# Moving the low part of the gated units from GpSimd to VectorE in a four-layer trunk kernel

## Chip, core and metric

The kernel runs on one core of one Trainium2 chip. The metric is the device time of one execution in microseconds (us). Before the change it is 3089.18 us, the median of 3 runs (3087.67 to 3090.58).

## What is computed

The reference is a trunk of four layers over 528 positions (16 learned ones and 512 of the input) of width 1024. Each layer has a token mixer and then a gated feed-forward part. Only the feed-forward part matters here:

```
def conv_glu_ffn(a, w_up, conv_w, conv_b, w_down):
    u = a @ w_up
    u = lax.conv_general_dilated(
        u, conv_w[:, None, :].astype(u.dtype), window_strides=(1,),
        padding=[(CONV_WIDTH - 1, 0)], dimension_numbers=("NWC", "WIO", "NWC"),
        feature_group_count=u.shape[-1]) + conv_b.astype(u.dtype)
    gate, val = jnp.split(u, 2, axis=-1)
    return (jax.nn.silu(gate) * val) @ w_down
```

It is `h = h + conv_glu_ffn(rms_norm(h, g), ...)`, with 2816 gated units (22 blocks of 128), a causal convolution of three taps on each unit, all in float32.

## The kernel before

**Split products.** TensorE multiplies operands that were rounded to a short format, so each float32 operand is kept as two parts: a high part (the rounded value) and a low part (value minus high part). A product is three matmuls: high by high, high by low, low by high (`project`, L226 to L238). This holds for weights and for activations.

**Weights.** They come as a stream of units of 128x1024 elements. SyncE loads a unit into `raw` (a ring of 4), ScalarE copies it rounded into `wr[..., 0]` (`round_unit`, L205), and GpSimd subtracts to make `wr[..., 1]` (`split_unit`, L213). Both work three units ahead of TensorE. A unit's place in the ring is free again when TensorE is done with it.

**The up loop** of a feed-forward part has 11 iterations in each of the four layers. An iteration makes two blocks of gated units (j = 0, 1), each from two tiles of 48 matmuls: the gate (s = 0) and the value (s = 1). In an iteration the tiles are numbered q = 2j + s, from 0 to 3. The order on each engine is that of the code:

- TensorE: four tiles, each after its weight unit is split (`lo_ready`) and its PSUM tile is free (`tile_free`, 4 tiles in a ring).
- VectorE, for each tile: L453 reads PSUM and scales into `ub`; L456, L459 and L462 are the three taps into `scr[:, s]`. After each second tile L468 multiplies silu of the gate by the value into `scr[:, 3]`: these are the "hidden" units. VectorE then goes on to the next L453.
- ScalarE: in each of four steps it first rounds a weight unit (L205), then either takes silu of the gate (L499, after L462 of an even tile) or copies `scr[:, 3]` into the high part of `hid` (L502, "hi", after L468).
- GpSimd: in each of four steps it splits a weight unit (L213); after steps 1 and 3 it waits for "hi" and subtracts it from `scr[:, 3]` into the low part of `hid` (L537, "lo").

`Order` objects count semaphore steps in a fixed sequence: `up_dve` for VectorE, `up_act` for ScalarE, `up_pool` for GpSimd's two "lo". L467 makes VectorE wait until the former "lo" has read `scr[:, 3]` before L468 writes over it.

**The down stage** follows: 24 weight units, three to an output tile, the contraction over `hid`. TensorE starts on it while VectorE is still in the last iteration of the up loop; only the last two blocks of `hid` are waited for one by one (`late`, L426). VectorE adds each output tile to `h` (L482, in the last layer L479). In the first three feed-forward parts the compiler put two loads of ScalarE's function tables into each iteration, one ahead of the rounding in step 0 and one ahead of the first silu; in the last part there are none.

Of the kernel before, what the change touches and what calls it, by code (L numbers as in the profile page):

```python
# [20 lines left out]
F32 = mybir.dt.float32  # L21
F32R = mybir.dt.float32r
ALU = mybir.AluOpType
# [29 lines left out]
KT = FFN // P  # L53
# [53 lines left out]
def trunk(nc, a, stages):  # L107
# [7 lines left out]
    with ctx:  # L115
        def sem(name):
            return ctx.enter_context(nc.semaphore(name))
# [3 lines left out]
        def sb(name, shape, dt=F32, at=None):  # L121

            size = 4
            for n in shape[1:]:
                size *= n
            size += -size % 32
            if at is None:
                at = place[0]
                place[0] += size
            return nc.alloc_sbuf_tensor_at(name, shape, dt, offset=at)  # L130
# [6 lines left out]
        hid = sb("hid", [P, KT, 2, T], F32R)  # L137
# [4 lines left out]
        scr = sb("scr", [P, 4, T])  # L142
# [28 lines left out]
        tail_hi = Order(sem("tail_hi"), ["hi"])  # L171
        tail_square = Order(sem("tail_square"), ["square"])
        tail_low = Order(sem("tail_low"), ["lo"])
        up_dve = Order(sem("up_dve"), [n for j in range(2) for n in
                                       [(n, j, s) for s in range(2) for n in ("tap0", "tap1", "conv")] + [("hidden", j)]])
        up_act = Order(sem("up_act"), [(n, j) for j in range(2) for n in ("silu", "hi")])
        up_pool = Order(sem("up_pool"), [("lo", j) for j in range(2)], start=1)
        pads = sem("pads")
        out_written = sem("out_written")
        def tile(g):  # L180
# [59 lines left out]
        def split_tiles(t, ks):  # L240
            return [(t[:, k, 0], t[:, k, 1]) for k in ks]
# [164 lines left out]
        def ffn_pe(pe, n, layer, u0, g0, last):  # L406
            x = split_tiles(xs, range(DT))
            ug, gg = u0, g0 + 1

            def up(s, i):  # L410
                pe.wait_ge(lo_ready, ug + s + 1 + i * 4)
                pe.wait_ge(tile_free, gg + s - 3 + i * 4)
                project(pe, tile(gg + s), (ug + s) % RING, 0, x, True, True, unit_done)

            first_tiles_pe(pe, n, u0, g0)
            for s in range(2, 4):
                up(s, 0)
            with pe.Fori(1, KT // 2) as i:
                for s in range(4):
                    up(s, i)  # L420
            ug, gg = u0 + 2 * KT, gg + 2 * KT


            end = (layer + 1) * (KT // 2) - 1
            pe.wait_ge(up_pool.sem, up_pool.done(("lo", 1), end - 1))
            late = {KT - 2 + j: (up_pool.sem, up_pool.done(("lo", j), end)) for j in range(2)}  # L426
            with pe.Fori(0, DT // 4) as i:
                for m in range(4):
                    pe.wait_ge(tile_free, gg + m - 3 + i * 4)
                    k0 = 0  # L430
                    for j, nb in enumerate(DOWN):
                        u = ug + 3 * m + j
                        pe.wait_ge(lo_ready, u + 1 + i * 12)
                        x, before = split_tiles(hid, range(k0, k0 + nb)), {k - k0: w for k, w in late.items()}
                        if last:
                            project_real(pe, flat(gg + m), u % RING, x, j == 0, j == 2, unit_done, before)
                        else:
                            project(pe, tile(gg + m), u % RING, 0, x, j == 0, j == 2, unit_done, before)
                        k0 += nb

        def ffn_dve(dve, n, layer, u0, g0, last):
            norm_dve(dve, n, g0)
            gg = g0 + 1
            R = layer * (KT // 2)
            dve.wait_ge(convp_landed, 16 * (layer + 1))
            dve.wait_ge(pads, 1)
            with dve.Fori(0, KT // 2) as i:
                for j in range(2):
                    for s in range(2):
                        q = 2 * j + s  # L450
                        cp = lambda c, q=q: convp[:, bass.ds(q + 4 * i, 1), c]
                        dve.wait_ge(unit_done, u0 + q + 1 + i * 4)
                        dve.tensor_tensor(halves(ub[:, s, 2:]), tile(gg + q), halves(rstd[:]), ALU.mult)\  # L453
                           .then_inc(tile_free, 1)
                        dve.wait_ge(tile_free, gg + q + 1 + i * 4)
                        dve.tensor_scalar(scr[:, s], ub[:, s, 2:], cp(2), cp(3), ALU.mult, ALU.add)\  # L456
                           .then_inc(up_dve.sem, up_dve.one(("tap0", j, s)))
                        dve.wait_ge(up_dve.sem, up_dve.done(("tap0", j, s), R + i))
                        dve.scalar_tensor_tensor(scr[:, s], ub[:, s, 1:T + 1], cp(1), scr[:, s], ALU.mult, ALU.add)\  # L459
                           .then_inc(up_dve.sem, up_dve.one(("tap1", j, s)))  # L460
                        dve.wait_ge(up_dve.sem, up_dve.done(("tap1", j, s), R + i))
                        dve.scalar_tensor_tensor(scr[:, s], ub[:, s, 0:T], cp(0), scr[:, s], ALU.mult, ALU.add)\  # L462
                           .then_inc(up_dve.sem, up_dve.one(("conv", j, s)))
                    dve.wait_ge(up_dve.sem, up_dve.done(("conv", j, 1), R + i))
                    dve.wait_ge(up_act.sem, up_act.done(("silu", j), R + i))

                    dve.wait_ge(up_pool.sem, up_pool.done(("lo", j), R + i) - 1)  # L467
                    dve.tensor_tensor(scr[:, 3], scr[:, 2], scr[:, 1], ALU.mult)\  # L468
                       .then_inc(up_dve.sem, up_dve.one(("hidden", j)))
            ug, gg = u0 + 2 * KT, gg + 2 * KT  # L470
            setup = setup_of(n + 1)
            if setup:
                setup[2](dve)
            dve.wait_ge(up_pool.sem, up_pool.done(("lo", 1), R + KT // 2 - 1))
            def down(m, i):
                dve.wait_ge(unit_done, ug + 3 * m + 3 + i * 12)
                if last:
                    hm = h[:, m + 4 * i, META:T]
                    dve.tensor_tensor(hm, flat(gg + m)[:, 0:SEQ], hm, ALU.add).then_inc(tile_free, 1)  # L479
                else:  # L480
                    hm = h[:, m + 4 * i].rearrange("p (a b) -> p a b", a=2)
                    dve.tensor_tensor(hm, tile(gg + m), hm, ALU.add).then_inc(tile_free, 1)  # L482
                    dve.wait_ge(tile_free, gg + m + 1 + i * 4)
                    tail_low_(dve, n + 1, m, i)
                    tail_sum_(dve, n + 1, m, i)
            for m in range(DT):
                down(m, 0)
                if setup:
                    setup[3](dve, m)
# [35 lines left out]
                tail_square_(act, n + 1, m)  # L525

        def ffn_pool(pool, n, layer, u0, g0, last):
            R = layer * (KT // 2)
            with pool.Fori(0, KT // 2) as i:
                for s in range(4):  # L530
                    split_unit(pool, u0 + AHEAD + s, i, 4)
                    j = s // 2
                    if s % 2 == 1:
                        pool.wait_ge(up_act.sem, up_act.done(("hi", j), R + i))
                        lo = hid[:, bass.ds(i * 2 + j, 1), 1].rearrange("p a b -> p (a b)")
                        hi = hid[:, bass.ds(i * 2 + j, 1), 0].rearrange("p a b -> p (a b)")
                        pool.tensor_tensor(lo, scr[:, 3], hi.bitcast(F32), ALU.subtract)\  # L537
                            .then_inc(up_pool.sem, up_pool.one(("lo", j)))
            ug = u0 + 2 * KT
            if last:  # L540
                for u in range(ug + AHEAD, n_units):
                    split_unit(pool, u)
                return
            with pool.Fori(0, DT // 4) as i:
                for m in range(4):
                    for j in range(3):
                        split_unit(pool, ug + AHEAD + 3 * m + j, i, 12)
# [1804 lines left out]

        @block.gpsimd
        def _(pool):
            pool.sem_inc(up_pool.sem, 1)
            for u in range(3):
                split_unit(pool, u)
            for n, (kind, name, u0, g0) in enumerate(at):
                last = n == len(at) - 1 and not DEBUG
                if kind == "ffn":  # L2360
                    ffn_pool(pool, n, int(name[3]) - layer0, u0, g0, last)
                else:
                    mixer[n]["pool"](pool)
# [199 lines left out]
```

## Time and profile before

| what | value |
|---|---|
| median time of 3 runs | 3089.18 us |
| profiled execution: span (the one time that the profile has of it) | 3092.0 us |
| TensorE busy with matmuls | 2902.5 us (94%) |
| VectorE busy | 2051.3 us (66%) |
| ScalarE busy | 977.8 us (32%) |
| GpSimd busy | 1305.6 us (42%) |
| mean granted TensorE clock | 0.962 |
| "lo" on GpSimd (L537) | 88 of them, 134.8 us |
| weight splits on GpSimd (L213) | 422, 1089.7 us |

The busy shares are means over the whole execution, whose stages have different limits. The four up loops run from about 398.6 to 666.7, 1180.4 to 1446.2, 1826.0 to 2092.0 and 2712.8 to 2977.0 us: some 1064 us together.

### The profile page before, as it was taken

How to read it: one execution, taken by the hardware profiler on the slowest of the kernel's cores; microseconds unless marked ns; L12 is line 12 of the kernel's file. 1: busy time of each engine (PE TensorE's matmuls, PEld its weight loads, DVE VectorE, ACT ScalarE, POOL GpSimd, SP SyncE). 2: the span in 40 equal slices, each digit the busy share in tenths (PEclk: the TensorE clock that was granted, in tenths of full speed). 3: DMA queues.
4: the chain of work that ended last, by engine and by line, in shares of the span. 5: the costliest groups of instructions: out<-in, count | busy, mean ns of one | idle time of the engine just before them, and what ended most of it. 6: DMA issues, size and time to landing. Idle time of an engine off the chain costs nothing. (4 is left out here: it accounts for less than half of the span.)

```text
span 3092.0 us, 58993 instructions
## 1 busy us (share of the span) xinstructions
PE 2902.5 (94%) x23024; PEld 2730.1 (88%) x23024; DVE 2051.3 (66%) x2708; ACT 977.8 (32%) x1403; POOL 1305.6 (42%) x598
## 2 busy tenths in 40 slices
PE   7899999999899979999977999999999999999999
PEld 6676899999888879999867999999989889899987
DVE  7677388861577747888979578882324535688840
ACT  3232333332444423333146333333212122222221
POOL 3111245564222224555453345555434243356563
PEclk9788899999999989999978999999999999999999
DMA  4111122233211112323220222323322222123332
GB/s 137 28 34 34 51 74 87 84 104 98 77 54 54 54 49 75 88 81 91 87 72 2 63 77 87 88 83 115 113 84 82 76 90 69 48 75 88 88 109 82
DMA packets 66413, 234.54 MB, mean 76 GB/s; under 512 B 8144, under 2 KB 8912, under 8 KB 65776
## 3 DMA queue, kind: packets, MB, share of 16 engines
q1 hardware_dynamic: 63648, 225.70, 24.7%
q10 hardware_dynamic: 2640, 7.02, 0.7%
q8 instruction: 97, 1.59, 0.2%
q14 instruction: 28, 0.23, 0.0%
HBM read 230.60 MB, written 2.10 MB: 75 GB/s over the span
## 5 line engine op out<-in xcount | busy, mean ns | idle before, releaser
L235 PE MATMUL ps<-xs,wr 128*128 128x264 f32 x13056 | 1642.3, 287 | 46.3 <-POOL wr L213 35.2
L235 PEld LDWEIGHTS ps<-xs,wr 128*128 128x128 f32 x13056 | 1606.5, 190 | 77.1 <-issue 51.6
L213 POOL TENSOR_TENSOR wr<-raw,wr 128x1024 fp32r<-128x1024 f32 x422 | 1089.7, 2586 | 1356.7 <-ACT wr L205 1356.0
L235 PE MATMUL ps<-hid,wr 128*128 128x264 f32 x5472 | 675.5, 286 | 19.1 <-POOL wr L213 11.5
L235 PEld LDWEIGHTS ps<-hid,wr 128*128 128x128 f32 x5472 | 671.1, 191 | 22.4 <-POOL wr L213 13.4
L205 ACT ACTIVATE wr<-raw 128x1024 fp32r<-128x1024 f32 x422 | 441.0, 1050 | 423.8 <-PE ps L235 349.1
L462 DVE SCALAR_TENSOR_TENSOR scr<-ub,convp,scr 128x528 f32<-128x528 f32 x176 | 447.9, 2545 | 24.0 <-DVE scr L459 0.6
L459 DVE SCALAR_TENSOR_TENSOR scr<-ub,convp,scr 128x528 f32<-128x528 f32 x176 | 216.9, 1232 | 26.6 <-DVE scr L456 17.4
L537 POOL TENSOR_TENSOR hid<-scr,hid 128x528 f32 x88 | 134.8, 1532 | 222.7 <-ACT hid L502 222.7
L502 ACT ACTIVATE hid<-scr 128x528 f32 x88 | 56.8, 646 | 404.6 <-DVE scr L468 404.6
L499 ACT ACTIVATE scr<-scr 128x528 f32<-128x528 f32 x88 | 56.9, 646 | 337.0 <-DVE scr L462 337.0
L482 DVE TENSOR_TENSOR h<-ps,h 128x528 f32<-128x528 f32 x24 | 17.0, 708 | 193.5 <-PE ps L235 193.3
L456 DVE TENSOR_SCALAR scr<-ub,convp 128x528 f32<-128x528 f32 x176 | 109.8, 624 | 49.6 <-DVE ub L453 49.6
L222 PE MATMUL ps<-hid,wr 128*128 128x512 f32 x528 | 123.0, 394 | 1.6 <-POOL wr L213 1.6
L453 DVE TENSOR_TENSOR ub<-ps,rstd 128x528 f32<-128x528 f32 x176 | 123.0, 699 | 0.9 <-DVE rstd L324 0.9
L222 PEld LDWEIGHTS ps<-hid,wr 128*128 128x128 f32 x528 | 98.9, 188 | 25.4 <-POOL wr L213 2.9
L1258 ACT ACTIVATE work<-work 128x528 f32<-128x528 f32 (+2 forms) x120 | 57.6, 517 | 159.2 <-DVE work L1139 78.3
L350 ACT ACTIVATE xs<-h,gains 128x528 fp32r<-128x528 f32 x56 | 41.0, 736 | 156.6 <-DVE h L482 68.0
L366 DVE SCALAR_TENSOR_TENSOR xs<-h,gains,xs 128x528 fp32r<-128x528 f32 x56 | 67.8, 1218 | 25.1 <-ACT xs L350 23.9
L479 DVE TENSOR_TENSOR h<-ps,h 128x512 f32<-128x512 f32 x8 | 5.5, 691 | 107.0 <-PE ps L222 107.0
L468 DVE TENSOR_TENSOR scr<-scr 128x528 f32<-128x528 f32 x88 | 62.4, 709 | 17.5 <-DVE scr L462 14.7
L2097 DVE TENSOR_TENSOR work<-ps,rstd 128x528 f32<-128x528 f32 x32 | 22.3, 707 | 74.2 <-PE ps L235 73.3
(268 smaller groups left out, 2423.1 us busy)
## 6 DMA issues: line engine op xcount, KB each, us to landing
raw<-in_stream SPq DMA_DIRECT2D x422, 512.0 KB, 3.6
work<-in_ret_tab ACTq DMA_DIRECT2D x4, 1056.0 KB, 5.5
h<-in_h SPq DMA_DIRECT2D x8, 264.0 KB, 6.5
out<-h SPq DMA_DIRECT2D x8, 256.0 KB, 4.5
work<-in_s_b ACTq DMA_DIRECT2D x1, 512.0 KB, 3.6
work<-in_s_c ACTq DMA_DIRECT2D x1, 512.0 KB, 5.0
convp<-in_convp ACTq DMA_DIRECT2D x4, 88.0 KB, 2.5
work<-in_mla_tab ACTq DMA_DIRECT2D x1, 264.0 KB, 2.9
```

The costliest lines, as they stand in the source:

```text
L205: act.activation(wr[:, s, 0].rearrange("p a b -> p (a b)"), raw[:, s, :], ACT.Copy).then_inc(hi_ready, 1)
L213: pool.tensor_tensor(wr[:, s, 1].rearrange("p a b -> p (a b)"), raw[:, s, :], wr[:, s, 0].rearrange("p a b -> p (a b)").bitcast(F32), ALU. ...
L222: mm = pe.matmul(out[:, 0:SEQ], wr[:, slot, w, k], x[k][v][:, META:T], start=start and k == 0 and p == 0, stop=stop and k == len(x) - 1 an ...
L235: mm = pe.matmul(out[:, q], wr[:, slot, w, b0 + k], x[k][v][:, q * HALF:(q + 1) * HALF], start=start and k == 0 and p == 0, stop=stop and ...
L366: eng.scalar_tensor_tensor(xs[:, m + 4 * i, 1], h[:, m + 4 * i], gain_of(n, m, i), xs[:, m + 4 * i, 0].bitcast(F32), ALU.mult, ALU.subtrac ...
L453: dve.tensor_tensor(halves(ub[:, s, 2:]), tile(gg + q), halves(rstd[:]), ALU.mult)\
L456: dve.tensor_scalar(scr[:, s], ub[:, s, 2:], cp(2), cp(3), ALU.mult, ALU.add)\
L459: dve.scalar_tensor_tensor(scr[:, s], ub[:, s, 1:T + 1], cp(1), scr[:, s], ALU.mult, ALU.add)\
L462: dve.scalar_tensor_tensor(scr[:, s], ub[:, s, 0:T], cp(0), scr[:, s], ALU.mult, ALU.add)\
L468: dve.tensor_tensor(scr[:, 3], scr[:, 2], scr[:, 1], ALU.mult)\
L537: pool.tensor_tensor(lo, scr[:, 3], hi.bitcast(F32), ALU.subtract)\
L1258: act.activation(out, x, func, **kw).then_inc(o.sem, o.one(name))
```

## The change

VectorE takes over the two subtractions that form the low part of the gated units. That of j = 0 is put into its order right behind L453 of tile 2, that of j = 1 behind the second L468, at the end of the iteration. Both wait for ScalarE's "hi". GpSimd is left with the weight splits. The semaphore order `up_pool` goes away, with the wait at L467; TensorE and VectorE's own wait after the loop go by `up_dve`.

```
-        up_dve = Order(sem("up_dve"), [n for j in range(2) for n in
-                                       [(n, j, s) for s in range(2) for n in ("tap0", "tap1", "conv")] + [("hidden", j)]])
+        up_dve = Order(sem("up_dve"), [(n, 0, s) for s in range(2) for n in ("tap0", "tap1", "conv")] + [("hidden", 0), ("lo", 0)] +
+                       [(n, 1, s) for s in range(2) for n in ("tap0", "tap1", "conv")] + [("hidden", 1), ("lo", 1)])
-        up_pool = Order(sem("up_pool"), [("lo", j) for j in range(2)], start=1)
...
-            pe.wait_ge(up_pool.sem, up_pool.done(("lo", 1), end - 1))
-            late = {KT - 2 + j: (up_pool.sem, up_pool.done(("lo", j), end)) for j in range(2)}
+            pe.wait_ge(up_dve.sem, up_dve.done(("lo", 1), end - 1))
+            late = {KT - 2 + j: (up_dve.sem, up_dve.done(("lo", j), end)) for j in range(2)}
...
+            def low(j, i):
+
+                dve.wait_ge(up_act.sem, up_act.done(("hi", j), R + i))
+                lo = hid[:, bass.ds(i * 2 + j, 1), 1].rearrange("p a b -> p (a b)")
+                hi = hid[:, bass.ds(i * 2 + j, 1), 0].rearrange("p a b -> p (a b)")
+                dve.tensor_tensor(lo, scr[:, 3], hi.bitcast(F32), ALU.subtract).then_inc(up_dve.sem, up_dve.one(("lo", j)))
...
+                        if q == 2:
+                            low(0, i)
...
-                    dve.wait_ge(up_pool.sem, up_pool.done(("lo", j), R + i) - 1)
                     dve.tensor_tensor(scr[:, 3], scr[:, 2], scr[:, 1], ALU.mult)\
                        .then_inc(up_dve.sem, up_dve.one(("hidden", j)))
+                low(1, i)
...
-            dve.wait_ge(up_pool.sem, up_pool.done(("lo", 1), R + KT // 2 - 1))
+            dve.wait_ge(up_dve.sem, up_dve.done(("lo", 1), R + KT // 2 - 1))
...
                     split_unit(pool, u0 + AHEAD + s, i, 4)
-                    j = s // 2
-                    if s % 2 == 1:
-                        pool.wait_ge(up_act.sem, up_act.done(("hi", j), R + i))
-                        lo = hid[:, bass.ds(i * 2 + j, 1), 1].rearrange("p a b -> p (a b)")
-                        hi = hid[:, bass.ds(i * 2 + j, 1), 0].rearrange("p a b -> p (a b)")
-                        pool.tensor_tensor(lo, scr[:, 3], hi.bitcast(F32), ALU.subtract)\
-                            .then_inc(up_pool.sem, up_pool.one(("lo", j)))
...
-            pool.sem_inc(up_pool.sem, 1)
```

## Rows read from the trace of the kernel before

**Rows 1.** Busy time by engine in the first up loop: length, busy us, granted clock.

```profile
398.60:666.70 268.10, 258.94 (x2110) 255.27 (x2109) 239.02 (x198) 95.39 (x106) 145.96 (x64) 1.00 0.28 83
```

**Rows 2.** TensorE's waits in the first, second and last up loop: us, times, longest.

```profile
PE ps L235 <- POOL wr L213: 9.2, 10, 1.0
...
PE ps L235 <- POOL wr L213: 6.5, 18, 0.5
...
PE ps L235 <- POOL wr L213: 4.7, 17, 0.3
```

**Rows 3.** Timeline, one iteration of the first up loop: start, us, instruction.

```profile
542.92 0.71 DVE L468 TENSOR_TENSOR scr<-scr 128x528 f32<-128x528 f32 x1
543.55 0.70 DVE L453 TENSOR_TENSOR ub<-ps,rstd 128x528 f32<-128x528 f32 x1
543.77 0.65 ACT L502 ACTIVATE hid<-scr 128x528 f32 x1 [4.53 <-DVE scr L468]
...
544.52 0.55 DVE L456 TENSOR_SCALAR scr<-ub,convp 128x528 f32<-128x528 f32 x1 [0.26 <-DVE ub L453]
...
545.23 1.59 DVE L459 SCALAR_TENSOR_TENSOR scr<-ub,convp,scr 128x528 f32<-128x528 f32 x1 [0.16 <-DVE scr L456]
...
546.87 2.37 POOL L213 TENSOR_TENSOR wr<-raw,wr 128x1024 fp32r<-128x1024 f32 x1 [0.61 <-ACT wr L205]
546.96 2.85 DVE L462 SCALAR_TENSOR_TENSOR scr<-ub,convp,scr 128x528 f32<-128x528 f32 x1
...
555.12 0.71 DVE L468 TENSOR_TENSOR scr<-scr 128x528 f32<-128x528 f32 x1
...
555.97 0.64 ACT L502 ACTIVATE hid<-scr 128x528 f32 x1 [4.54 <-DVE scr L468]
556.52 1.04 ACT L205 ACTIVATE wr<-raw 128x1024 fp32r<-128x1024 f32 x1
556.83 1.68 DVE L456 TENSOR_SCALAR scr<-ub,convp 128x528 f32<-128x528 f32 x1 [0.38 <-DVE ub L453]
556.89 1.33 POOL L537 TENSOR_TENSOR hid<-scr,hid 128x528 f32 x1 [2.47 <-ACT hid L502]
558.18 2.58 POOL L213 TENSOR_TENSOR wr<-raw,wr 128x1024 fp32r<-128x1024 f32 x1
...
561.46 0.77 DVE L462 SCALAR_TENSOR_TENSOR scr<-ub,convp,scr 128x528 f32<-128x528 f32 x1
...
567.53 0.71 DVE L468 TENSOR_TENSOR scr<-scr 128x528 f32<-128x528 f32 x1
```

**Rows 4.** Timeline, the same marks in an iteration of the second up loop.

```profile
1262.64 0.71 DVE L468 TENSOR_TENSOR scr<-scr 128x528 f32<-128x528 f32 x1 [0.23 <-DVE scr L462]
...
1266.68 2.67 DVE L462 SCALAR_TENSOR_TENSOR scr<-ub,convp,scr 128x528 f32<-128x528 f32 x1
...
1274.74 0.71 DVE L468 TENSOR_TENSOR scr<-scr 128x528 f32<-128x528 f32 x1 [0.21 <-DVE scr L462]
...
1278.79 2.85 DVE L462 SCALAR_TENSOR_TENSOR scr<-ub,convp,scr 128x528 f32<-128x528 f32 x1
```

**Rows 5.** Timeline, the same marks in the last up loop.

```profile
2879.29 0.71 DVE L468 TENSOR_TENSOR scr<-scr 128x528 f32<-128x528 f32 x1 [0.21 <-DVE scr L462]
...
2883.34 2.68 DVE L462 SCALAR_TENSOR_TENSOR scr<-ub,convp,scr 128x528 f32<-128x528 f32 x1
```

**Rows 6.** Timeline, end of the first up loop and start of its down stage.

```profile
665.95 0.71 DVE L468 TENSOR_TENSOR scr<-scr 128x528 f32<-128x528 f32 x1
...
669.00 7.58 POOL L213 TENSOR_TENSOR wr<-raw,wr 128x1024 fp32r<-128x1024 f32 x3
...
671.45 3.78 PE L235 MATMUL ps<-hid,wr 128*128 128x264 f32 x29 [0.80 <-POOL wr L213]
```

**Rows 7.** Timeline of a down stage: VectorE waking after ScalarE.

```profile
704.34 0.74 ACT L350 ACTIVATE xs<-h,gains 128x528 fp32r<-128x528 f32 x1 [4.69 <-DVE h L482]
...
705.18 0.77 DVE L366 SCALAR_TENSOR_TENSOR xs<-h,gains,xs 128x528 fp32r<-128x528 f32 x1 [0.87 <-ACT xs L350]
```

More of the change, by code:

```diff
@@ L527, in ffn_pool @@
         def ffn_pool(pool, n, layer, u0, g0, last):
-            R = layer * (KT // 2)
             with pool.Fori(0, KT // 2) as i:
```

## The prediction, on record before the run

> **What bounds the kernel now.** I read the page first, where TensorE is busy for 94% of the span, and then asked for the stretches of the four up loops, because only they change. In the first loop TensorE is busy 258.94 of 268.10 us at a granted clock of 1.00 [rows 1], so it is nearly the limit, but not quite. Its waits there are for GpSimd's weight split: 9.2 us in the first loop, 6.5 in the second (the third repeats it), 4.7 in the last [rows 2]. These 9.2 + 6.5 + 6.5 + 4.7 = 26.9 us are all that could be won in the loops, as a faster loop would hit TensorE itself.
>
> The waits name GpSimd, but the timeline shows what GpSimd waits for. VectorE goes from one instruction to the next with gaps of 0.1 to 0.4 us, and what ends them is VectorE itself [rows 3]. ScalarE's silu and "hi" wait for VectorE, its weight roundings stand behind them in its queue, and the splits wait for the roundings. So VectorE's program sets the period: from 542.92 to 567.53, that is 24.61 us in the first loop, against 258.94 / 11 = 23.5 us of matmuls.
>
> Of these 24.61 us many are not VectorE's own work. L462 takes 0.77 us at 561.46 and 2.85 us at 546.96; in the second case a split began at 546.87 and ended at 549.24, and L462 ended 0.57 later. L456 takes 0.55 us or, with "lo" at 556.89 to 558.22, 1.68, and ends 0.29 after "lo" [rows 3]. The reader is to see that taps on VectorE and subtractions on GpSimd exclude each other: who asks second waits until the other has ended. It goes the other way as well: the split at 558.18 ran 2.58 us, ending 2.25 after L456 ended (558.51 to 560.76). So each iteration has six holds, by four splits and two "lo".
>
> **The change part by part.** Removed from GpSimd: two "lo" per iteration. In the first loop they hold L456 for 1.68 - 0.55 = 1.13 us and L459 for 1.59 - 0.77 = 0.82 us [rows 3]. Added to VectorE: two subtractions with the shape of L468, 0.71 us each [rows 3]. Those four numbers alone would make the period shorter. But the new instruction must wait for "hi", which itself waits for L468, so VectorE's queue stands still while ScalarE copies; behind it stand L456 of tile 2, and at the iteration's end all of the next tile 0. I therefore lay the new order out from the end of L468, called 0.
>
> The lag from the end of "hi" to VectorE's start isn't in the trace. The nearest rows: GpSimd's "lo", with the same two operands, starts 556.89 - 556.61 = 0.28 after "hi" [rows 3]; VectorE starts L366 0.10 after ScalarE's L350 [rows 7]. I take 0.28, since the new instruction computes the same addresses, and keep 0.10 as the lower end.
>
> *From the second L468 to the end of the next tile 0 (first three loops).* "hi" runs from 0.14 to 0.79, the low part from 1.07 to 1.78. L453 starts 0.63 after an L468 starts, so at 1.70; L456 0.97 later, at 2.67, until 3.22; L459 would start at 3.38 (0.71 after L456's start). The split is asked for at 546.87 - 543.63 = 3.24, which ScalarE's queue sets, not VectorE's; it comes first and ends at 5.61. L459 ends 0.57 later at 6.18, L462 (0.14 gap, 0.77) at 7.09. Before it was 549.81 - 543.63 = 6.18 [rows 3], and 1281.64 - 1275.45 = 6.19 in the second loop [rows 4]. So +0.91 us, ten times per loop. With a lag of 0.10, L459 starts at 3.20, ahead of the split, and ends at 3.97; the split ends 2.25 later, L462 at 6.79: +0.61.
>
> *The same stretch in the last loop*, without table loads: the rounding follows "hi" at once (556.52 against 555.97, for 1.04 us), so the split is asked for at about 1.8, before L456 at 2.67, and ends at 4.17. L456 ends at 4.46, L459 (0.16, 0.77) at 5.39, L462 at 6.30. Before: 2886.02 - 2880.00 = 6.02 [rows 5]. So +0.28 with either lag.
>
> *From the first L468 to the end of tile 2.* L453 runs while "hi" does; the low part runs from 1.07 to 1.78; L456 follows at 1.70 and ends at 2.25. The rounding ends at 557.56 - 555.83 = 1.73, so the split comes just behind L456 and ends at 4.50, L459 at 5.07, L462 at 5.98. Before: 562.23 - 555.83 = 6.40 in the first loop [rows 3], where "lo" and split held two taps in a row, and 1269.35 - 1263.35 = 6.00 in the others [rows 4]. So -0.42 and -0.02, eleven times per loop. With a lag of 0.10: -0.60 and -0.20. If the split wins this close race, the course is that of the last loop above, 6.30: -0.10 and +0.30.
>
> *The removed wait at L467.* In the last three loops L468 starts 0.21 to 0.23 after L462 [rows 4, 5]; in the first no such gap is shown (0.13 between other neighbours). If the third wait makes the difference, 0.09 x 22 x 3 = 5.9 us go; I take half, -3.0, and keep 0 and -5.9.
>
> *After the loop.* At 671.45, 4.79 after the last L468, TensorE gets a split that stood behind "lo" (669.00) [rows 6]. Now it starts behind its rounding, at about 1.8, and ends at 4.2. TensorE's own earlier work lasted until 671.45 - 0.80, which is 3.99. So -0.55 in each layer, -2.2 in all. The last low part is ready at 1.78, earlier than before, so the `late` waits cost nothing.
>
> *Sum.* First loop 10 x 0.91 - 11 x 0.42 = +4.5; second and third 10 x 0.91 - 11 x 0.02 = +8.9 each; last 10 x 0.28 - 11 x 0.02 = +2.6; together +24.9. With -2.2 and -3.0 it is +19.7: the span goes from 3092.0 to 3111.7. The median of the runs lies 2.8 us below that span, so the prediction is 3089.2 + 19.7 = 3109. TensorE has room: a period of some 25.1 against 23.5. Loads and TensorE's other waits move with the period and are hidden by it.
>
> *Bounds.* Lag 0.10 everywhere: -0.5 + 2 x 3.9 + 0.6 = +7.9, less 2.2 and 5.9: -0.2 us. Lag 0.28, the close race lost, the gap unchanged: 8.0 + 2 x 12.4 + 6.1 - 2.2 = +36.7 us.
>
> *A rule against this.* By rows the subtraction takes 1.33 us on GpSimd unhindered and should take 0.71 on VectorE, as L468 does [rows 3]. The Trainium skill's GPSIMD Engine Reference, section Engine selection, says that elementwise work belongs on VectorE, because GpSimd is about twice as slow with two inputs. The trace agrees with the ratio. By the rule alone, counting durations and not the wait for "hi", the sum would be -16 us (second rival), against +19.7 by the order laid out above.
>
> **The rivals.**
> 1. *The lag is short and the gains cancel the wait* (lower bound): 3083 to 3095, middle 3089. For it: 0.10 after L350 [rows 7]. Against: L366 there needs no address from the loop counter.
> 2. *Only the durations count.* The holds removed are 1.13 + 0.82 in the first loop and 0.82 + 0.82 (as L459) in the others, the work added 1.42: 11 x (0.53 + 3 x 0.22) + 2.2 = 15 to 16 us faster, 3073. It decides if "hi" is ready when VectorE asks, that is if ScalarE needed under 0.1 us after L468; "hi" starts 0.14 after and runs 0.65 [rows 3], so little speaks for it.
> 3. *The splits were the limit.* Freed of "lo", GpSimd splits earlier, and TensorE's waits vanish: -26.9, 3062. It decides if VectorE's period falls to 23.5. Against: splits wait for ScalarE, and it for VectorE.
> 4. *The close races fall badly* (upper bound): 3126. One mechanism, the split ahead of L456 in tile 2; the margin is 0.03 us or a little more.
>
> **How the numbers follow.** Forecast with sums between +7 and +30: 0.57. Rival 4: 0.14. Rival 1: 0.16. Rival 2: 0.06. Rival 3: 0.07. About 0.2%, some 6 us, is what a measurement tells from no change. So faster 0.13, same 0.16, slower 0.71. The range goes from the lower bound, 3088, to the upper, 3127; rivals 2 and 3 and a little beyond, under 2 in 10, are left out.
>
> **What would show it.** Right: no L537 on GpSimd; a subtraction on VectorE of 0.71 us, starting about 1.07 us after each L468 ends, with idle time released by ScalarE's L502; a period near 25.1 us in the first three loops and 24.4 in the last; in tile 0 of the first loops L459 held and L462 at 0.77; TensorE's waits for splits longer by the same amounts; 0.5 us less in the hole after each loop. Wrong: a low part that starts within 0.9 us of L468, tile-2 splits that begin before L456, L453 taking over 0.7 us beside a split, or a granted clock below 1.00 in a loop, where TensorE would become the limit.

## The result, and the profile after

The changed kernel takes 3102.78 us (median of 4 runs, 3101.79 to 3109.01) against 3088.43 us before (4 runs, 3085.59 to 3090.58): a ratio of 1.0043, with a 95% interval of 1.0023 to 1.0063, or 14 us (7 to 19) slower. A second measurement of the same kernel, below, gave 1.0097 (1.0069 to 1.0124).

The profiled execution has a span of 3101.8 us against 3092.0, but these two numbers mix two things. The parts that the change touches are the four up loops and the down stages behind them. From the start of the first L453 of each loop to the start of the last addition of its down stage they took 1538.0 us together before and 1559.9 after: +21.9 us. What lies outside took 1554.0 and 1541.9: -12.1 us, in code that the change doesn't touch. The view of stretches shows where most of it lies: the length of the stretch, the busy us of TensorE, its weight loads, VectorE, ScalarE and GpSimd, then the granted clock. First the stretch ahead of the first loop in the kernel before:

```profile
0.00:398.60 398.60, 352.75 (x2329) 290.91 (x2330) 259.03 (x591) 121.60 (x256) 81.30 (x38) 0.86 0.19 57
```

and then the same stretch and the first and second loop in the kernel after:

```profile
0.00:390.20 390.20, 339.79 (x2329) 282.54 (x2330) 259.33 (x591) 121.25 (x256) 82.04 (x38) 0.89 0.19 59
390.30:663.90 273.60, 260.99 (x2102) 255.25 (x2102) 234.69 (x219) 95.42 (x106) 114.15 (x43) 1.00 0.27 81
1175.30:1446.60 271.30, 261.47 (x2104) 255.65 (x2103) 231.79 (x218) 95.42 (x106) 116.99 (x43) 1.00 0.27 81
```

The first mixer ran with the clock at the higher level (2.4 GHz) for more of the time, a mean of 0.89 instead of 0.86, and was 8.4 us shorter. In the loops the clock is 1.00 in both, and the first loop went from 268.1 us [rows 1] to 273.6. The loops are the clean comparison.

The loops' new order, in the first loop (start, us, engine, line): the product is now L474, the low part on VectorE L451, and L453, L456, L459, L462 are L458, L463, L466, L469; the split is L212.

```profile
537.60 0.71 DVE L474 TENSOR_TENSOR scr<-scr 128x528 f32<-128x528 f32 x1
538.45 0.65 ACT L509 ACTIVATE hid<-scr 128x528 f32 x1 [4.43 <-DVE scr L474]
...
539.35 0.71 DVE L451 TENSOR_TENSOR hid<-scr,hid 128x528 f32 x1 [1.04 <-ACT hid L509]
539.97 0.70 DVE L458 TENSOR_TENSOR ub<-ps,rstd 128x528 f32<-128x528 f32 x1
...
540.93 0.55 DVE L463 TENSOR_SCALAR scr<-ub,convp 128x528 f32<-128x528 f32 x1 [0.26 <-DVE ub L458]
...
541.54 2.37 POOL L212 TENSOR_TENSOR wr<-raw,wr 128x1024 fp32r<-128x1024 f32 x1 [4.55 <-ACT wr L204]
541.64 2.84 DVE L466 SCALAR_TENSOR_TENSOR scr<-ub,convp,scr 128x528 f32<-128x528 f32 x1 [0.15 <-DVE scr L463]
...
544.62 0.77 DVE L469 SCALAR_TENSOR_TENSOR scr<-ub,convp,scr 128x528 f32<-128x528 f32 x1
...
550.61 0.71 DVE L474 TENSOR_TENSOR scr<-scr 128x528 f32<-128x528 f32 x1
...
552.46 0.71 DVE L451 TENSOR_TENSOR hid<-scr,hid 128x528 f32 x1 [0.53 <-ACT hid L509]
553.09 2.73 DVE L463 TENSOR_SCALAR scr<-ub,convp 128x528 f32<-128x528 f32 x1
553.13 2.39 POOL L212 TENSOR_TENSOR wr<-raw,wr 128x1024 fp32r<-128x1024 f32 x1 [3.12 <-ACT wr L204]
...
556.88 0.77 DVE L469 SCALAR_TENSOR_TENSOR scr<-ub,convp,scr 128x528 f32<-128x528 f32 x1
```

Against [rows 3] the reader is to see three things. At the end of the iteration VectorE stands idle for 1.04 us, released by ScalarE's copy: the new wait. The split of step 0 now meets L466, one tap earlier than before, and the last tap runs in 0.77. In tile 2 (from 550.61) the first tap and the split start within 0.04 us of each other. The tap's recorded start is the earlier one, and still the split goes first: L463 takes 2.73 instead of 0.55. In the second loop the tap is 0.13 us ahead, and it goes the other way:

```profile
1286.08 0.71 DVE L451 TENSOR_TENSOR hid<-scr,hid 128x528 f32 x1 [0.42 <-ACT hid L509]
1286.71 0.55 DVE L463 TENSOR_SCALAR scr<-ub,convp 128x528 f32<-128x528 f32 x1
1286.84 2.66 POOL L212 TENSOR_TENSOR wr<-raw,wr 128x1024 fp32r<-128x1024 f32 x1 [3.22 <-ACT wr L204]
1287.41 2.66 DVE L466 SCALAR_TENSOR_TENSOR scr<-ub,convp,scr 128x528 f32<-128x528 f32 x1 [0.15 <-DVE scr L463]
```

The two stretches of an iteration, between the starts of the products, in steady state:

```
                        loop 1   loop 2   loop 3   loop 4
first to second, before  12.41    12.11    12.11    12.11
                 after   12.25    11.95    12.33    11.95
second to first, before  12.20    12.30    12.30    12.13
                 after   13.01    13.11    13.10    12.35
first L453 to last product, before  267.28 265.13 265.15 263.38
                            after   273.58 271.32 275.50 263.99
```

TensorE's waits for splits grew in the first loop from 9.2 [rows 2] to 12.5 us, and in the second from 6.5 to 9.2:

```profile
PE ps L234 <- POOL wr L212: 12.5, 19, 1.1
...
PE ps L234 <- POOL wr L212: 9.2, 10, 0.9
```

In the third they grew from 6.4 to 14.1. In the last, whose waits the prediction had grow a little, they went from 4.7 to 3.7.

Behind the first loop the hole of 0.80 us [rows 6] shrank to 0.18, as the split (666.38) stands behind its rounding alone:

```profile
663.86 0.71 DVE L474 TENSOR_TENSOR scr<-scr 128x528 f32<-128x528 f32 x1
...
666.38 7.58 POOL L212 TENSOR_TENSOR wr<-raw,wr 128x1024 fp32r<-128x1024 f32 x3 [3.12 <-ACT wr L204]
...
668.83 3.40 PE L234 MATMUL ps<-hid,wr 128*128 128x264 f32 x26 [0.18 <-POOL wr L212]
```

### The profile page after: what moved, and what is told of

Same layout as the page of the kernel before. It is cut to its first block and busy times, and to the rows that moved or that the text cites. A ratio compares the mean times of both kernels' runs of the same rounds, so it can differ in the third digit from the quotient of the medians.

```text
span 3101.8 us, 58904 instructions
## 1 busy us (share of the span) xinstructions
PE 2894.4 (93%) x23024; PEld 2720.7 (88%) x23024; DVE 2036.3 (66%) x2796; ACT 977.4 (32%) x1403; POOL 1157.1 (37%) x510
## 5 line engine op out<-in xcount | busy, mean ns | idle before, releaser
L212 POOL TENSOR_TENSOR wr<-raw,wr 128x1024 fp32r<-128x1024 f32 x422 | 1073.9, 2548 | 1739.3 <-ACT wr L204 1738.6
L469 DVE SCALAR_TENSOR_TENSOR scr<-ub,convp,scr 128x528 f32<-128x528 f32 x176 | 302.9, 1721 | 24.8 <-DVE scr L466 0.6
L466 DVE SCALAR_TENSOR_TENSOR scr<-ub,convp,scr 128x528 f32<-128x528 f32 x176 | 237.6, 1350 | 26.6 <-DVE scr L463 21.8
L463 DVE TENSOR_SCALAR scr<-ub,convp 128x528 f32<-128x528 f32 x176 | 160.5, 912 | 35.4 <-DVE ub L458 35.4
L458 DVE TENSOR_TENSOR ub<-ps,rstd 128x528 f32<-128x528 f32 x176 | 123.2, 700 | 0.9 <-DVE rstd L323 0.9
L451 DVE TENSOR_TENSOR hid<-scr,hid 128x528 f32 x88 | 62.4, 709 | 66.8 <-ACT hid L509 66.8
L365 DVE SCALAR_TENSOR_TENSOR xs<-h,gains,xs 128x528 fp32r<-128x528 f32 x56 | 67.4, 1212 | 24.5 <-ACT xs L349 23.2
L340 DVE TENSOR_TENSOR sqsum<-sqsum,scr 128x528 f32<-128x528 f32 x64 | 65.9, 1029 | 8.3 <-ACT scr L357 6.4
```

Source lines behind the costliest of these rows:

```text
L212: pool.tensor_tensor(wr[:, s, 1].rearrange("p a b -> p (a b)"), raw[:, s, :], wr[:, s, 0].rearrange("p a b -> p (a b)").bitcast(F32), ALU. ...
L340: dve.tensor_tensor(sqsum[:], sqsum[:], scr[:, 2 + m % 2], ALU.add)\
L365: eng.scalar_tensor_tensor(xs[:, m + 4 * i, 1], h[:, m + 4 * i], gain_of(n, m, i), xs[:, m + 4 * i, 0].bitcast(F32), ALU.mult, ALU.subtrac ...
L451: dve.tensor_tensor(lo, scr[:, 3], hi.bitcast(F32), ALU.subtract).then_inc(up_dve.sem, up_dve.one(("lo", j)))
```

## The experiments

The last column is the time of loops and down stages in the trace, against the 1538.0 us of the kernel before; it repeated within 0.2 us where one kernel was profiled twice, while what lies outside went from 1539.6 to 1563.8 us over all kernels.

```
run               median   before   ratio (95% interval)      loops and down stages
the change        3102.78  3088.43  1.0043 (1.0023 - 1.0063)  1559.9  +21.9
change_again      3121.68  3090.20  1.0097 (1.0069 - 1.0124)  1560.1  +22.1
low0_only         3078.40  3088.38  0.9970 (0.9955 - 0.9985)  1532.2   -5.8
low1_only         3116.69  3088.38  1.0080 (1.0062 - 1.0097)  1570.5  +32.5
low1_no_wait      3084.13  3088.38  0.9985 (0.9971 - 0.9998)  1529.9   -8.1
third_wait        3117.94  3088.38  1.0094 (1.0074 - 1.0114)  1563.6  +25.6
half_splits       3030.91  3088.14  0.9812 (0.9796 - 0.9827)  1478.9  -59.1
peeled            3094.37  3088.14  1.0023 (1.0009 - 1.0037)  1542.8   +4.8
before_peeled     3074.32  3090.20  0.9946 (0.9927 - 0.9966)  1529.2   -8.8
low1_behind_453   3061.45  3088.81  0.9922 (0.9898 - 0.9946)  1513.6  -24.4
low0_behind_456   3101.16  3088.14  1.0038 (1.0025 - 1.0052)  1549.1  +11.1
low1_behind_456   3037.57  3088.14  0.9848 (0.9827 - 0.9869)  1486.0  -52.0
both_behind_456   3035.73  3088.81  0.9836 (0.9819 - 0.9852)  1484.1  -53.9
```

**Which half costs?** Each half of the change alone:

```
 low0_only:  if q == 2: low(0, i)        # on VectorE; "lo" of j = 1 stays on GpSimd
 low1_only:  low(1, i) after the loop over j   # on VectorE; "lo" of j = 0 stays on GpSimd
```

> Only the first low part of an iteration (j = 0) goes to VectorE, the second stays on GpSimd. Theory of the order (VectorE sets the period; the new instruction costs its wait for "hi" and its 0.71 us, and saves the hold by "lo"): only the stretch from the first product to the second changes, by -0.17 us in three loops and +0.21 in the third, as in the changed kernel; with 11 iterations each about -3 us, between -8 and +5 since the split and the first tap meet closely there. Theory of durations only: half of 14 us, so -7 us.

> Only the second low part (j = 1, at the end of the iteration) goes to VectorE, the first stays on GpSimd. Theory of the order: the stretch from the second product to the next first product keeps its +0.8 us in three loops and +0.2 in the last, ten times each: +26 us, less 2 us after the loops: about +24 us, more than the whole change. Theory of durations only: -7 us, less 2: -9 us.

The first half alone is faster, ratio 0.9970, with 5.8 us less in the loops; the second alone slower, 1.0080, with 32.5 us more. So the cost is at the end of the iteration, as the theory of the order has it, and the theory of durations, which gave a gain for both, falls. The second half cost 8 us more than expected: in low1_only the stretch between first and second product grew to 12.49 us in the second and last loop. There the gap ahead of tile 3's first tap was 0.38 us instead of 0.28, so that the second tap asked at the same moment as the split, and lost:

```profile
1298.76 0.56 DVE L464 TENSOR_SCALAR scr<-ub,convp 128x528 f32<-128x528 f32 x1 [0.38 <-DVE ub L461]
1299.47 2.96 DVE L467 SCALAR_TENSOR_TENSOR scr<-ub,convp,scr 128x528 f32<-128x528 f32 x1 [0.15 <-DVE scr L464]
1299.47 2.39 POOL L213 TENSOR_TENSOR wr<-raw,wr 128x1024 fp32r<-128x1024 f32 x1 [2.27 <-ACT wr L205]
```

**Is it the wait or the instruction?**

```
-                dve.wait_ge(up_act.sem, up_act.done(("hi", j), R + i))
+                (j == 1) dve.wait_ge(up_dve.sem, up_dve.done(("hidden", j), R + i))
-                dve.tensor_tensor(lo, scr[:, 3], hi.bitcast(F32), ALU.subtract)
+                (j == 1) dve.tensor_tensor(lo, scr[:, 3], rstd[:], ALU.subtract)
```

> The changed kernel, but the second low part subtracts another tile that is long ready (rstd), so that VectorE doesn't wait for ScalarE's "hi" there; TensorE waits for "hi" itself. It leaves out the true low part of every second block. Theory of the order: the low part starts about 0.2 us after the product instead of 1.07, the tap before the split's request is over before the split comes, and the last tap of tile 0 ends some 0.9 us earlier, ten times in three loops: -27 us against the changed kernel, -2 in the last loop, so about -14 us against the kernel before. If it is the instruction itself and the holds that cost, and not the wait: at most 5 us less than the changed kernel, so +9 to +14 us.

Against the change the loops and down stages lost 30.0 us (1559.9 to 1529.9), where 29 were expected; the ratio to the kernel before is 0.9985 (0.9971 to 0.9998). The same instruction with the same length, but without the wait, makes the kernel no slower than before. (Against the kernel before, the loops and down stages lose 8.1 us and not the 14 expected, because the change had cost them 21.9 and not 14.) The low part (L455) now starts 0.17 us after the product, both first taps are over before the split comes, and it holds the last tap, as it did before the change:

```profile
1289.66 0.71 DVE L478 TENSOR_TENSOR scr<-scr 128x528 f32<-128x528 f32 x1
...
1290.54 0.71 DVE L455 TENSOR_TENSOR hid<-scr,rstd 128x528 f32 x1 [0.17 <-DVE scr L478]
...
1293.60 2.38 POOL L212 TENSOR_TENSOR wr<-raw,wr 128x1024 fp32r<-128x1024 f32 x1 [4.63 <-ACT wr L204]
1293.74 2.80 DVE L473 SCALAR_TENSOR_TENSOR scr<-ub,convp,scr 128x528 f32<-128x528 f32 x1
```

**Do the holds set the period?**

```
-                    split_unit(pool, u0 + AHEAD + s, i, 4)
+                    split_unit(pool, u0 + AHEAD + s, i, 4, BLK * P // 2)   # columns 0 to 511 only
```

> The changed kernel, but in the up loops GpSimd splits only the first 512 of 1024 columns of each weight unit; it leaves out the low part of the other half of the weights there. Theory of the holds (VectorE's taps wait until a split has ended, and this sets the period): each of the four holds of an iteration gets about 1.2 us shorter, VectorE's iteration falls from about 25 to some 20 us, and TensorE becomes the limit, at 23.0 us as with both low parts behind the first tap: some -85 us against the changed kernel, -70 against the kernel before. If VectorE's own instructions and its wait for "hi" set the period, and the holds are only idle time passed on: as the changed kernel, +14 us.

With splits of 1.3 us the loops and down stages lose 81 us against the change (1559.9 to 1478.9; 85 were expected), and TensorE, the first busy time in the row of the second loop, has no idle time left:

```profile
1165.70:1411.80 246.10, 246.10 (x2043) 246.10 (x2043) 186.52 (x218) 95.36 (x106) 58.71 (x43) 1.00 0.30 90
```

VectorE now waits for TensorE (us, times, longest), which it did in no up loop before:

```profile
DVE ub L458 <- PE ps L234: 23.9, 27, 1.2
```

So shortening work on GpSimd, which is idle more than half of a loop, speeds up VectorE's program: the two hold each other. The holds themselves got shorter with the splits. In the same loop a held first tap takes 1.47 us where the change had 2.73, and ends 0.29 after the split as before:

```profile
1304.50 1.29 POOL L212 TENSOR_TENSOR wr<-raw,wr 128x512 fp32r<-128x512 f32 x1 [3.19 <-ACT wr L204]
1304.61 1.47 DVE L463 TENSOR_SCALAR scr<-ub,convp 128x528 f32<-128x528 f32 x1 [0.28 <-DVE ub L458]
```

By itself this run can't tell whether TensorE gained by shorter holds on VectorE or by splits that are simply ready sooner. The runs below can: with splits of full length, and VectorE's work only put in another order, TensorE becomes the limit as well.

**What was the wait at L467 worth?**

```
                     dve.wait_ge(up_act.sem, up_act.done(("silu", j), R + i))
+                    dve.wait_ge(up_dve.sem, up_dve.done(("conv", j, 0), R + i))
```

> The changed kernel with a third wait put back ahead of the product (on a step of VectorE's own that is long past). Theory that the removed wait at L467 was worth 0.09 us for each of 88 products: +8 us against the changed kernel, so about +22 us against the kernel before, with 0.1 us more between the last tap and the product. If the gap had another cause: as the changed kernel, +14 us.

The gap is back. It is 0.03 in the first loop of the changed kernel and 0.12 or 0.14 in the others, too short for the view to list, and here

```profile
  DVE scr L469: 15.8, 66
```

in the last three loops (66 products); in the first it is 0.12, again under what the view lists. In the first, second and last loop that is 0.09 more for each product, as expected, and these loops, from first L453 to last product, grew by 1.9, 1.9 and 1.6 us. The third shrank by 0.9: its close race in tile 2 was now won (12.04 instead of 12.33), while the gap ahead of the first product of each iteration grew by 0.19 and not 0.09, for a reason that isn't known. Hence +3.7 in the sum, not +8.

**Where could the low parts stand?** Four kernels move them to later places; they have a semaphore of their own, and where the second is moved, the first iteration of VectorE's loop is written out ahead of it, since there is no former one to finish. The edit of both_behind_456:

```
                         dve.tensor_scalar(scr[:, s], ub[:, s, 2:], cp(2), cp(3), ALU.mult, ALU.add)\
                            .then_inc(up_dve.sem, up_dve.one(("tap0", j, s)))
+                        if q == 0 and not first:
+                            low(1, i - 1)
+                        if q == 2:
+                            low(0, i)
...
-                low(1, i)
+            (after the loop) low(1, KT // 2 - 1)
```

> The changed kernel, but the second low part stands behind the first instruction of the next iteration (the one that reads PSUM), so that VectorE works while ScalarE copies "hi"; the first iteration is written out ahead of the loop, and the two low parts have a semaphore of their own. Theory of the order: VectorE reaches the taps of tile 0 about 0.9 us earlier; the split asks at 3.24 us after the product, the last tap at about 3.29, so the split still holds it, and the stretch is as long as in the kernel before: -27 us in three loops and -3 in the last against the changed kernel, so about -16 us against the kernel before. If the split comes second, more: down to TensorE's limit of 23.5 us an iteration, some -28 us. Theory that the instruction's own time and holds cost, not the wait: +10 us or more.

> As the run with the second low part behind the PSUM instruction, but each of the two low parts stands one instruction later still, behind the first tap of its tile. Theory of the order: in three loops the split of step 0 then meets the end of tile 0 and holds the first tap of tile 1 instead of a last one, and in tile 2 the low part, not a tap, shares the time with the rounding: VectorE's iteration falls below TensorE's 23.5 us in these loops, which then sets the period, so about 0.9 us less an iteration; in the last loop -0.4 us an iteration: about -30 us against the kernel before. Theory that only durations count: the place makes no difference, -16 us as with any other place.

> Only the second low part stands behind the first tap of the next iteration's tile 0; the first stays where the change has it. Theory of the order: the stretch to the next first product is 11.2 to 11.4 us in three loops and 11.8 in the last, as with both moved, instead of 13.0 to 13.1 and 12.35; the other stretch as in the changed kernel: some -60 us in the loops against the changed kernel, so about -36 us against the kernel before. If most of the gain came from the first low part: at most -10 us.

> Only the first low part is moved behind the first tap of its tile; the second stays at the end of the iteration. Theory of the order: the stretch from the first to the second product is 11.7 to 11.8 us instead of 11.95 to 12.3: about -14 us against the changed kernel, so 0 to +8 us against the kernel before, as the wait at the iteration's end stays. If most of the gain came from the first low part: -30 us or more.

> The changed kernel with its first iteration written out ahead of the loop and a semaphore of its own for the low parts, as in the runs that move the low parts, and nothing moved. Theory of the order: as the changed kernel, +14 us (+8 to +22: the close race in tile 2 may go either way by loop). If writing out the iteration or the other semaphore gave part of the gain: clearly below that, under +5 us.

The control moves nothing: peeled has 17 us less in loops and down stages than the change. Some 9 of these are the first iterations: with constant addresses and wait values VectorE's instructions follow each other without the gaps of 0.15 to 0.28 us, so that in the second loop the first product comes after 7.77 us instead of 8.72 and the second 11.19 later instead of 11.97. First the control's start of the second loop:

```profile
1165.14 0.71 DVE L458 TENSOR_TENSOR ub<-ps,rstd 128x528 f32<-128x528 f32 x1
1165.88 0.55 DVE L463 TENSOR_SCALAR scr<-ub,convp 128x528 f32<-128x528 f32 x1
1166.47 0.77 DVE L466 SCALAR_TENSOR_TENSOR scr<-ub,convp,scr 128x528 f32<-128x528 f32 x1
1167.27 0.77 DVE L469 SCALAR_TENSOR_TENSOR scr<-ub,convp,scr 128x528 f32<-128x528 f32 x1
```

The other 8 are the close race, which the control wins in all four loops (11.85 to 11.96); whether the writing out or the separate semaphore made it win isn't separated. So my expectation for it was too high by these two, and the moved kernels are to be measured against it: from its 1542.8 us, low1_behind_453 takes away 29, low1_behind_456 57, both_behind_456 59. (low0_behind_456 isn't written out, and is 11 us below the change.) Nearly all of it comes from the second low part. Against the kernel before, low1_behind_456 gave -51 us where -36 were expected, low1_behind_453 -27 where -16 were, and both_behind_456 -53 where -30 were. The control's 17 us account for the first two: low1_behind_456 takes 57 from it where 60 against the change were expected, low1_behind_453 29 where 30 were. For both_behind_456 the expectation had the split hold the first tap of tile 1, and 23.5 us as the least that an iteration can take, where the later iterations of the second loop take about 23.2. In its second loop the last tap of tile 0 (L471) ends before the split has done more than ask, and the first tap of tile 1 (at 1268.21) comes when the split is over:

```profile
1261.59 0.71 DVE L475 TENSOR_TENSOR scr<-scr 128x528 f32<-128x528 f32 x1
1262.22 0.70 DVE L458 TENSOR_TENSOR ub<-ps,rstd 128x528 f32<-128x528 f32 x1
1262.43 0.65 ACT L514 ACTIVATE hid<-scr 128x528 f32 x1 [4.51 <-DVE scr L475]
...
1263.64 0.70 DVE L450 TENSOR_TENSOR hid<-scr,hid 128x528 f32 x1
...
1265.17 0.77 DVE L471 SCALAR_TENSOR_TENSOR scr<-ub,convp,scr 128x528 f32<-128x528 f32 x1
...
1265.53 2.67 POOL L213 TENSOR_TENSOR wr<-raw,wr 128x1024 fp32r<-128x1024 f32 x1 [4.63 <-ACT wr L205]
...
1267.22 0.71 DVE L458 TENSOR_TENSOR ub<-ps,rstd 128x528 f32<-128x528 f32 x1 [1.29 <-PE ps L235]
```

The split then runs, until 1268.20, while VectorE waits for TensorE and reads PSUM. TensorE is the limit in this loop, 248.10 of 248.10 us:

```profile
1152.20:1400.30 248.10, 248.10 (x2060) 248.10 (x2060) 215.60 (x218) 95.51 (x106) 113.76 (x43) 1.00 0.30 89
```

both_behind_456 is the fastest version that leaves nothing out: 0.9836 (0.9819 to 0.9852) of the time before. Not all of that is the place of the low parts: the kernel before gains by written-out first iterations too (before_peeled, next), and against that one the loops and down stages of both_behind_456 are 45 us shorter, not 54.

**The scatter outside the loops, and the gaps by themselves.** The last two kernels are the change once more, and the kernel before with only its first iteration written out (`iteration(0)` and then `Fori(1, KT // 2)`).

> The changed kernel once more, unedited, with more rounds: the four loops and down stages grew by 21.9 us in its first trace, but its time by 14.4 us. If what lies outside the loops scatters from run to run and is not changed: nearer to +22 us, with the same loops in the trace. If the change also shortened something outside the loops by some 7 us: +14 us again.

> The kernel before, with only the first iteration of VectorE's up loop written out ahead of the loop. Theory that addresses from the loop counter put gaps between VectorE's instructions (0.15 to 0.28 us each), which constant addresses don't: some 1.7 us less in the first iteration of each loop, -7 us in all. If those gaps are only semaphore time: no change.

The change repeated its loops within 0.2 us (1560.1), but what lies outside took 1563.8 us instead of 1541.9, and the median is 31 us above before. 13 of these 22 us lie ahead of the first loop, where the mean granted clock was 0.84 and not 0.89:

```profile
0.00:403.40 403.40, 357.82 (x2329) 296.19 (x2330) 257.20 (x591) 121.78 (x256) 81.24 (x38) 0.84 0.19 57
```

So the loops' +22 us is the change's effect, and the first measurement and the second scatter around it. before_peeled lost 8.8 us in the loops and down stages, ratio 0.9946, and no semaphore was taken away. The four first iterations, up to the product that begins the second, lost 7.2 of them, where 7 were expected. The later iterations changed as well, by -3.7 us in the first loop and +1.9 in the second; why isn't known. The first two products follow their last tap after 0.03 us although the third wait is there: with a constant value that wait costs nothing.

## Why the prediction was right

Forecast: 3109, 19.7 us slower; measured: 14 (7 to 19) and 31 (21 to 38) us in the two comparisons, 21.9 in the parts concerned. The direction and the mechanism held. That the 21.9 come so near to the 19.7 is partly luck: the removed wait gave back 5 us more than forecast, and a race lost in two loops cost 7 us more. The steps by their sizes are:

- **VectorE sets the period; taps and GpSimd's subtractions exclude each other.** Shown by half_splits together with both_behind_456. That who asks second waits holds only down to some hundredths of a us: in all the traces here a tap whose recorded start was up to 0.06 us ahead of a split's was the one that was held, and from 0.08 on the split was.
- **The lag from "hi" to the low part: 0.28 taken.** Measured: 0.25 at the end of the iteration (539.10 to 539.35), 0.26 or 0.36 in tile 2. The lower end, 0.10, and with it rival 1, is out.
- **Second product to the end of tile 0: +0.91 in three loops, +0.28 in the last.** Measured between products +0.81, +0.81, +0.80 and +0.22, the gap at L467 (0.09) included. Right, and low1_no_wait shows that the wait is what it hangs on.
- **First product to the end of tile 2: -0.42 and -0.02, -0.10 and +0.30 if the race is lost.** It was lost in loops 1 and 3 and won in 2 and 4: -0.16 and +0.22, -0.16 and -0.16. With the gap's 0.09 these are -0.07, +0.31, -0.07, -0.07, so the prediction's four values are met within 0.05. What failed is that I let one outcome hold for all loops, and made the lost race a rival of its own. The margin of 0.03 us that I took for a win is one that the traces show lost; the two loops that won it had 0.14.
- **The removed wait: -3.0, half of 5.9.** Measured 0.09 for each product in all four loops, the first included (0.13 to 0.03), some 8 us. This term was mis-sized by 5 us; third_wait confirms its price, in three of the four loops.
- **After the loop: -2.2.** The last addition of the down stage came 0.5 us earlier after the last product in three of four layers, and 0.0 in the second: -1.5.
- **Sum of the loops**: +4.5, +8.9, +8.9, +2.6 and -3.0 predicted, +21.9; measured +6.3, +6.2, +10.4, +0.6, together +23.5.
- **Rival 2, durations only,** fell with low1_only. By the Trainium skill's GPSIMD Engine Reference, section Engine selection, elementwise work belongs on VectorE. The durations agree with it (0.71 us for 1.33 to 1.57). They don't give the time: the same two instructions of 0.71 us lose 21.9 us in one place and gain 53.9 in another (both_behind_456, some 9 of them by the written-out iteration), where durations alone gave a gain of 15 to 16 in either.
- **Rival 3, splits as the limit,** fell too: GpSimd without "lo" left TensorE waiting longer, not shorter. But its bound was wrong: I took TensorE's 258.94 us of busy time as the least an iteration can take (23.5 us). half_splits needs 11.19 + 11.95 = 23.14 us between products in the second loop, with TensorE busy throughout, against 24.41 before. (The 246.10 us of that loop's row can't be set against the 258.94: 2043 matmuls fall into it, against 2110.) Busy TensorE of the kernel before was not TensorE at its peak, and more was there to be won than the 27 us of its waits: both_behind_456's loops and down stages are 45 us shorter than before_peeled's.

Not settled: why the gap ahead of the low part in tile 2 is 0.26 us in two loops and 0.36 in the others, on which the race hangs. That it is arithmetic on loop counters is argued from before_peeled, not shown for this gap.

## What to carry to other kernels

An instruction that is moved to the engine that sets the period brings its wait along: price the idle time of that engine, and put the instruction where the producer's time is already filled with other work. One or two instructions later made a loss of 14 to 31 us a gain of 53, some 9 of which are the written-out first iterations. Where two engines exclude each other, lay out who asks first; a tenth of a microsecond decided here, and the loops of one kernel differed by as much, so price both outcomes for each loop.

## What the runs showed of the hardware that was not expected

- VectorE reading PSUM and one SBUF tile isn't held by a split: in both_behind_456 L458 takes 0.71 us at 1267.22 while a split runs from 1265.53 to 1268.20. 46 such reads lie wholly within a split in this run and in low1_behind_456, and each takes 0.70 or 0.71.
- A third wait ahead of the product, on a semaphore step that is long past, cost 0.09 us where its value comes from a loop counter (third_wait, 0.12 to 0.21), and nothing where the value is constant (before_peeled's first iterations, 0.03).
- Addresses and wait values from a loop counter put 0.15 to 0.28 us between VectorE's dependent instructions; with constant ones the same instructions follow within 0.04 us (peeled: 1165.14 + 0.71 to 1165.88). How much of it is the addresses and how much the waits isn't separated.
- The time scattered by 22 us between two profiles of one program (after and change_again), all of it outside the loops and down stages; 13 of them lie ahead of the first loop, where the mean granted clock was 0.89 in one and 0.84 in the other.
